# Hybrid retention and attention layer on 8 cores: the first three operands loaded by five joint transfers in place of fifteen

### What does this kernel compute?

```python
rq, rk, rv, rg, aq, ak, av = jnp.split(x @ w_in, IN_SPLITS, axis=-1)   # w_in: 1024 x 2304
...
y_ret = retention(rq, rk, rv, rg, pos)                  # 4 heads, 64-wide q/k, 128-wide v
y_att = sliding_window_sink_attention(aq, ak, av, sinks, pos)
y = jnp.concatenate([y_ret, y_att], axis=-1)
h = layer_norm(ALPHA * h + y @ w_out, ln1_g, ln1_b)
h = layer_norm(ALPHA * h + conv_ffn(h, w_up, conv_w, conv_b, w_down), ln2_g, ln2_b)
h = h + jax.nn.sigmoid(h @ w_ple_gate) * (p @ w_ple_proj)
```

### What does the change do?

The three units are interleaved in DRAM by piece, and one transfer brings the piece of all three units; it needs their slots at even distances, so `akv` moves from slot 0 to slot 4, `rg0` from slot 4 to slot 0, and `akv`, `rk`, `xw` stand in slots 4, 8, 12. SyncE issues pieces 0, 2 and 4, ScalarE pieces 1 and 3. There is one semaphore for each piece, and TensorE waits once for each, ahead of the `rk` matmuls. Unit `x0`, which follows in slot 0, now waits for the projection of `rg0` where it waited for that of `akv`.

```diff
-LEAD = ["rk", "akv"]
+LEAD = ["akv", "rk", "xw"]
-SLOT = {"akv": 0, ... "rg0": 4, ...
+SLOT = {"akv": 4, ... "rg0": 0, ...
...
+        lead_tiles = over("lead_tiles", slots[FIRST], [3, STEP, UNIT])
+        akv_in, rk_in, x_in = (lead_tiles[:, i, 0, :] for i in range(3))
...
-        lead_in = {u: [sem(f"{u}_in{j}") for j in range(len(LEAD_CUTS) - 1)] for u in ("rk", "xw", "akv")}
+        lead_in = [sem(f"lead_in{j}") for j in range(len(LEAD_CUTS) - 1)]
...
+        def lead_piece(j):
+            a, b = (WIN * k for k in LEAD_CUTS[j:j + 2])
+            return (lead_tiles[:, :, 0, a:b],
+                    lead[3 * P * a:3 * P * b].rearrange("(p u c) -> p u c", p=P, u=3))
...
-            for j in range(len(LEAD_CUTS) - 1):
-                sp.dma_start(lead_tile("rk", j), lead_part("rk", j)).then_inc(lead_in["rk"][j], 16)
-                if j % 2:
-                    sp.dma_start(lead_tile("akv", j), lead_part("akv", j)).then_inc(lead_in["akv"][j], 16)
+            for j in range(0, len(LEAD_CUTS) - 1, 2):
+                sp.dma_start(*lead_piece(j)).then_inc(lead_in[j], 16)
                 if j == 2:
                     sp.dma_start(posi[:, :], pos_in).then_inc(pos_s, 16)
                     sp.dma_start(cst_a[:, :], cst_a_in).then_inc(cst_a_s, 16)
...
             for k in range(NK):
-                lead_piece("rk", k)
-                lead_piece("xw", k)
+                if k in LEAD_CUTS:
+                    pe.wait_ge(lead_in[LEAD_CUTS.index(k)], 16)
                 ...
-                lead_piece("akv", k)
...
-            for j in range(len(LEAD_CUTS) - 1):
-                act.dma_start(lead_tile("xw", j), lead_part("xw", j)).then_inc(lead_in["xw"][j], 16)
-                if j % 2 == 0:
-                    act.dma_start(lead_tile("akv", j), lead_part("akv", j)).then_inc(lead_in["akv"][j], 16)
+            for j in range(1, len(LEAD_CUTS) - 1, 2):
+                act.dma_start(*lead_piece(j)).then_inc(lead_in[j], 16)
...
-                act.wait_ge(lead_in["rk"][j], 16)
-            copy(rk_hi, slots[SLOT["rk"]][:, :]).then_inc(rk_hi_s, 1)
+                act.wait_ge(lead_in[j], 16)
+            copy(rk_hi, rk_in).then_inc(rk_hi_s, 1)
```

More of the change, by code:

```diff
@@ L71 @@
          "x1", "x1_hi", "x2", "x2_hi", "kx", "out3", "out0", "out1", "out2"]
-LEAD = ["rk", "akv"]
+LEAD = ["akv", "rk", "xw"]
 LEAD_CUTS = (0, 1, 2, 4, 6, NK)
-SLOT = {"akv": 0, "rq": 1, "aq0": 2, "aq1": 3, "rg0": 4, "rg1": 5, "xT0": 6, "xT1": 7, "rk": 8, "rv0": 9, "rv1": 10,
+SLOT = {"akv": 4, "rq": 1, "aq0": 2, "aq1": 3, "rg0": 0, "rg1": 5, "xT0": 6, "xT1": 7, "rk": 8, "rv0": 9, "rv1": 10,
         "rk_hi": 11, "xw": 12, "xT2": 13, "x0": 0, "x1": 1, "x2": 2, "x0_hi": 3, "x1_hi": 4, "x2_hi": 5, "kx": 6, "out3": 7,
@@ L94, with build @@
 SHARED = [u for u in UNITS if u not in PREVIOUS + OTHERS + LEAD] + ["ple"]
-def build(nc, lead, xw, x_units, w_units, cst_a_in, cst_q_in, cst_b_in, small_in, pos_in, conv_in, ln2, pT_in, out):
+def build(nc, lead, x_units, w_units, cst_a_in, cst_q_in, cst_b_in, small_in, pos_in, conv_in, ln2, pT_in, out):
     fp32, f32r = mybir.dt.float32, mybir.dt.float32r
@@ L124, in build @@
         rk_hi, rk_lo = parts[SLOT["rk_hi"]][:, :], parts[SLOT["rk"]][:, :]
-        xT = slots[SLOT["xw"]][:, :].rearrange("p (k t) -> p k t", k=NK)
+        FIRST, STEP = SLOT[LEAD[0]], SLOT[LEAD[1]] - SLOT[LEAD[0]]
+        assert [SLOT[u] for u in LEAD] == [FIRST + i * STEP for i in range(3)]
+        lead_tiles = over("lead_tiles", slots[FIRST], [3, STEP, UNIT])
+        akv_in, rk_in, x_in = (lead_tiles[:, i, 0, :] for i in range(3))
+        xT = x_in.rearrange("p (k t) -> p k t", k=NK)
         cst_a, cst_b = sb("cst_a", [A_END]), sb("cst_b", [B_END])
@@ L389, in _ @@
                 mm(bank(6)[:, 0:P], ones_rms[:, :], ones_rms[:, :], start=True, stop=True)
-            rk_w, akv_w = unit("rk", (NK, 256)), unit("akv", (NK, 256))
+            rk_w, akv_w = (x.rearrange("p (k m) -> p k m", k=NK) for x in (rk_in, akv_in))
             RK_BANK = (0, 7)
-            def lead_piece(u, k):
+            for k in range(NK):
                 if k in LEAD_CUTS:
-                    pe.wait_ge(lead_in[u][LEAD_CUTS.index(k)], 16)
-            for k in range(NK):
-                lead_piece("rk", k)
-                lead_piece("xw", k)
+                    pe.wait_ge(lead_in[LEAD_CUTS.index(k)], 16)
                 for n in range(PAIRS):
@@ L1022, in _ @@
             dve.wait_ge(proj_rk, 2)
-            split_lo(rk_lo, slots[SLOT["rk"]][:, :], rk_hi).then_inc(rk_lo_s, 1)
+            split_lo(rk_lo, rk_in, rk_hi).then_inc(rk_lo_s, 1)
             dve.wait_ge(sine_s, 2)
@@ L1489, with cut @@
     units = {u: by_partition(w) for u, w in units.items()}
-    def cut(w):
-        return np.concatenate([w[:, i * WIN:j * WIN].reshape(-1) for i, j in itertools.pairwise(LEAD_CUTS)])
-    lead = a(np.concatenate([cut(units[u]) for u in LEAD]))
+    def cut(*three):
+        return np.concatenate([np.stack([w[:, i * WIN:j * WIN] for w in three], 1).reshape(-1)
+                               for i, j in itertools.pairwise(LEAD_CUTS)])
     for f in range(NF):
@@ L1523 @@
         in_maps.append({
-            "lead": lead, "xw": cut(by_partition(window.T)), "x_units": a(np.stack(x_units)), "w_units": w_units,
+            "lead": a(cut(units["akv"], units["rk"], by_partition(window.T))), "x_units": a(np.stack(x_units)), "w_units": w_units,
             "cst_a_in": cst_a, "cst_q_in": a(cst_b[:, 0:B_IDENT]), "cst_b_in": a(cst_b[:, B_IDENT:B_END]),
```

### What did one profiled run look like?

One profiled execution on the slowest core, in us unless ns is written; L12 is line 12 of the kernel. 1 busy time (PEld: TensorE's weight loads), 2 busy tenths in 40 slices (PEclk: granted clock), 3 DMA queues, 4 the chain that ended last, 5 costly groups with the idle time before them and its releaser, 6 DMA issues.

```text
span 256.0 us, 5405 instructions; the slowest of 8 cores (252.2 to 256.0 us)
## 1 busy us (share of the span) xinstructions
PE 246.1 (96%) x1852; PEld 231.3 (90%) x1852; DVE 175.5 (69%) x373; ACT 108.6 (42%) x218; POOL 3.4 (1%) x15
## 2 busy tenths in 40 slices
PE   7589999999999999999999999999999999997995
PEld 7479999789999999999989999999999999995794
DVE  0068986788798686185788568777877747887722
ACT  0213320697712119712763464465456164461221
POOL 2000020000000000000000000000000000000000
PEclk9999999999999999999999999999999999999998
DMA  4999999993047806999999899999999999800002
GB/s 111 273 341 316 328 366 303 317 351 124 0 168 211 283 0 192 285 323 355 333 326 347 302 329 291 330 342 337 335 332 343 325 339 342 305 10 3 1 0 82
DMA packets 12074, 63.99 MB, mean 250 GB/s; under 512 B 1680, under 2 KB 3344, under 8 KB 4880
## 3 DMA queue, kind: packets, MB, share of 16 engines
q1 hardware_dynamic: 10512, 61.56, 72.8%
q10 hardware_dynamic: 1536, 2.10, 2.8%
HBM read 62.73 MB, written 0.52 MB: 247 GB/s over the span
## 4 chain that ended last, share of the span: by engine, by line
PE 77%; DMA 8%; DVE 8%; issue 3%; ACT 1%; ACTq 1%; DVEq 0%; SPq 0%
PE bank L669 20%; PE bank L370 7%; PE bank L599 6%; PE bank L376 5%; PE bank L363 5%; PE bank L365 4%; PE bank L364 4%; DMA slot<-lead 4%; DMA slot<-w_units 4%; PE bank L678 3%; PE bank L690 3%; PE bank L679 3%; DVE conv_ab L1321 2%; DVE down_lo L986 2%; PE bank L403 2%
## 5 line engine op out<-in xcount | busy, mean ns | idle before, releaser
L669 PEld LDWEIGHTS bank<-hT,slot 128*128 128x128 f32 x672 | 78.4, 190 | 1.9
L669 PE MATMUL bank<-hT,slot 128*128 128x130 f32 x672 | 78.9, 275 | 0.0
L1321 DVE SCALAR_TENSOR_TENSOR conv_ab<-bank,conv,conv_ab 128x128 f32<-128x128 f32 x84 | 29.3, 349 | 18.3 <-ACT conv_ab L943 13.8
L986 DVE TENSOR_TENSOR down_lo<-slot,down_hi 128x1024 fp32r<-128x1024 f32 x22 | 26.8, 1217 | 0.2
L782 ACT ACTIVATE down_hi<-slot 128x1024 fp32r<-128x1024 f32 x22 | 23.0, 1048 | 7.8 <-DMA slot<-w_units 7.8
L943 ACT ACTIVATE conv_ab<-bank,conv 128x128 f32<-128x128 f32 x42 | 19.0, 451 | 12.4 <-PE bank L669 12.4
L782 ACT ACTIVATE part<-slot 128x512 fp32r<-128x512 f32 (+1 forms) x20 | 17.5, 876 | 10.2 <-DMA slot<-lead 8.6
L678 PE MATMUL bank<-down_hi,g_hi 128*128 128x512 f32 x44 | 19.2, 436 | 1.8 <-DVE g_hi L1337 1.8
L955 ACT ACTIVATE conv_ab<-conv_ab 128x128 f32<-128x128 f32 x22 | 6.8, 311 | 31.9 <-DVE conv_ab L1321 31.9
L986 DVE TENSOR_TENSOR part<-slot,part 128x512 fp32r<-128x512 f32 (+1 forms) x20 | 20.1, 1006 | 0.0
L370 PE MATMUL bank<-slot,slot 128*128 128x130 f32 x160 | 18.0, 275 | 0.0
(11 more groups left out here) (226 smaller groups left out, 403.3 us busy)
## 6 DMA issues: line engine op xcount, KB each, us to landing
slot<-w_units SPq DMA_DIRECT2D x48, 1024.0 KB, 12.5
slot<-x_units SPq DMA_DIRECT2D x6, 1024.0 KB, 30.1
slot<-lead SPq DMA_DIRECT2D x4, 256.0 KB, 10.4
gains<-ln SPq DMA_DIRECT2D x1, 1024.0 KB, 10.8
ple_w<-w_units SPq DMA_DIRECT2D x1, 1024.0 KB, 12.9
slot<-xw ACTq DMA_DIRECT2D x3, 256.0 KB, 10.8
slot<-lead ACTq DMA_DIRECT2D x2, 256.0 KB, 10.5
slot<-lead SPq DMA_DIRECT2D x3, 128.0 KB, 3.2
```

Source lines behind the costliest of these rows:

```text
L669: last = mm(dst, w[:, part, k, :], x[:, k, :], start=k == 0, stop=k == NK - 1)
L986: return V.tensor_tensor(dst, src, hi.bitcast(fp32), ALU.subtract)
L1321: last = V.scalar_tensor_tensor(out=c, in0=u, scalar=par[:, 2 - back:3 - back], in1=c, op0=ALU.mult, op1=ALU.add)
```

### How fast was the old version?

| what | value |
|---|---|
| time, median of 3 runs | 255.46 us (255.23 to 255.91) |
| profiled execution: its own time; its span (slowest core, core 4) | 257.53 us; 256.0 us |
| spans of cores 0 to 7 | 254.8, 255.3, 253.6, 253.6, 256.0, 252.2, 255.1, 252.5 us |
| busy shares: PE, DVE, ACT | 96%, 69%, 42% |
| PE's waits for the three first units, cores 0 to 7 | 1.4, 1.8, 1.5, 1.6, 3.2, 0.9, 2.9, 1.5 us |
| DMA at 110 to 215 us; at 58 to 70 us | share 0.99, 331 GB/s; share 0.16, 55 GB/s |

### Did it help?

Change in run time: +0.67%.

The changed kernel took 257.45 us (median of 5 runs), the kernel before 255.23 us beside it. The ratio is 1.0067, with a 95% interval of 1.0038 to 1.0096: slower by about 1.7 us of 255 us.

The account below looks back on a forecast made before the run. The prediction took TensorE's waits for the first pieces, 3.2 us on core 4, as the gain's ceiling. It counted on about 1.2 us: 255.46 - 1.2 = 254.3 us, between 252.8 and 256.2 us.

Parts of the forecast that it names:

- the price of the first piece: At the kernel's start, the first matmuls wait for 0.39 MB instead of two small pieces; up to 1.65 us is absorbed.
- the gap at 8.79 us: TensorE's 1.65 us idle on core 4 ahead of the matmuls at 8.79 us, expected to absorb the first matmuls' delay.
- in the order in which TensorE needs them: At the front, all five joint transfers are queued by about 3 us in the order of TensorE's need.
- what the gain was read from: Core 4's three waits before 13.47 us, 3.2 us in all, as ceiling; a third to two thirds gained, about 1.2 us.
- Piece 2 was to be whole near 11 to 12 us: In the first loads, piece 2 of all three units can be whole near 11 to 12 us instead of 13.4.
- fewer issues would move the bytes sooner: Until 13.4 us DMA moves only 198 GB/s, SyncE held 2.70 us in one issue; fewer issues stand in the queues.
- The later load of the input unit: `x0`, loaded later behind `rg0`, falls into a backlog of queued transfers and should cost nothing.
- a change at the front does reach the end: A front gain reaches the end: later loads wait for TensorE to free slots; DMA share is 0.16 at 58 to 70 us.
- The way to slower that was named: Pieces 2 and 3 finish together; piece 2's `rk` matmuls wait past 13.47 us, adding 1.10 us: 256.6 us; slower chance 0.17.

### Why was the prediction wrong?

**Main cause.** The forecast was 254.3 us, faster; the kernel took 257.45 us, 0.67% slower. The cause is that the joint transfers travel two at a time, one in SyncE's queue and one in ScalarE's, and TensorE can do nothing until a whole one is there. In the profiled execution pieces 0 and 1, the operands of the first two of eight k-tiles, landed 0.8 to 1.3 us apart on four cores, and the first matmul started there at 7.2 to 7.6 us instead of about 5.0 us; on the other four TensorE stood 1.5 to 2.6 us for piece 2. With all five joint transfers in one queue, and nothing else changed, every core started at 4.7 to 5.7 us and the kernel stood at 0.9991 (0.9970 to 1.0012) of the kernel before, where the changed kernel stood at 1.0067 (1.0038 to 1.0096). The mean span of the cores, over all executions, was 254.2 us in the changed kernel, 252.9 us with one queue and 252.8 to 253.0 us before. The Trainium skill (DMA: Bandwidth & Descriptors, Issuing engines are not separate DMA queues) says that transfers from the scalar, sync and gpsimd queues run on the same 16 DMA engines and interleave; on one of the late cores the two transfers issued at the same moment, which landed after 6.2 and 7.0 us, agree.

**The clock makes it dearer.** On most cores several short gaps with matmuls between them became one stretch of 1.5 to 2.6 us. On six of eight cores TensorE then ran for a few microseconds at 1.2 GHz. With 16 warm-up matmuls in place of 8 the first projection was busy 14.20 us in place of 15.83 us, in the mean of the cores; the fifteen transfers, with 8 warm-up matmuls and the slots exchanged, had 14.99 us. In the executions of the changed kernel 14 of 32 cores had a mean granted clock of 0.994 or less, in those of the kernel before 3 of 368. What the clock is worth in the total is known only by estimate: with 16 warm-up matmuls the kernel came out at 1.0041 (1.0019 to 1.0062), an interval that overlaps that of the changed kernel, as the longer warm-up itself starts the work 1.0 us later. At that warm-up the mean span was 253.8 us with joint and 253.0 us with fifteen transfers, so 0.8 us of the 1.3 us lost is the arrival of the pieces, and about 0.5 us is left for the clock.

**The step that failed** is the price of the first piece. The first matmuls would wait for a larger transfer, and "up to 1.65 us of that delay is absorbed by the gap at 8.79 us", a wait of TensorE for its second k-tile in the kernel before. The idle time did shrink, by 0.64 us in the mean against the same fifteen transfers in the new slots, but the start moved by 1.35 us and the matmul time grew by 0.84 us. I took delays of the start as exchangeable against later gaps, and gave no price to the clock, because the kernel before showed none: there even a gap of 2.7 us on core 6 left the next matmuls at full rate. A second step failed with it, that the transfers would be served "in the order in which TensorE needs them". They were issued in that order into two queues, and pieces 0 and 1 were served side by side. A third weakness lies in what the gain was read from: one core, in an execution 2.1 us longer than the median. There piece 2 was whole only at 13.47 us; on the other seven cores its last part was there by 12.2 us, so a piece 2 at 11 to 12 us had little to give them.

**What held.** Piece 2 was to be whole near 11 to 12 us: it was there at 10.9 to 11.8 us on the four cores that started early, but at about 12.2 to 12.8 us on the other four. That fewer issues would move the bytes sooner held only weakly: up to 13.4 us the mean of the cores was 209 GB/s in place of 204 GB/s, and core 1, which moved 217 GB/s in place of 125 GB/s at 5 to 7 us, had moved 87 in place of 128 GB/s before that. The last piece was there somewhat earlier, 15.8 to 17.4 us by the start of ScalarE's copy of `rk`, where it was 16.1 to 18.0 us (means 16.7 and 17.0 us). It didn't help, since TensorE lacked the first pieces and not the last. The later load of the input unit that follows in the exchanged slot cost nothing: with the slots alone exchanged the ratio was 0.9992 (0.9978 to 1.0005). And a change at the front does reach the end: in the changed kernel the core that ended the projection at 21.40 us had a span of 252.2 us, and the one that ended it at 24.23 us 255.9 us.

**The way to slower that was named** was that both queues share the engines and a joint piece makes `rk` matmuls wait for `akv`, 256.6 us. That the queues share was right, but on the wrong pieces: pieces 2 and 3 landed about 1.6 to 3 us apart, and it was pieces 0 and 1 that came nearly together, on half of the cores; it also left out the clock. That a joint wait costs was right: with the fifteen transfers kept and the waits alone joined, the ratio was 1.0027 (1.0003 to 1.0051), 0.7 us.

**Open.** In the profiled execution piece 0 took 3.5 to 3.9 us on the even cores and 6.0 to 6.4 us on the odd ones; why wasn't tried. It is not fixed to these cores: in the execution with 16 warm-up matmuls the slow ones of the first 5 us were 0, 3, 5 and 7. Nor was a kernel tried with small joint pieces and the fifteen transfers' finer waits, or one with the fifteen transfers all in one queue.

### What carries over to other kernels?

As this case shows it, the first transfers of a kernel are judged by when the first matmul can start and by how long the longest idle stretch is, not by their number or the total rate. If operands are joined into one transfer, put the joined pieces into one queue in the order of use; in two queues the second piece took bandwidth here from the one that was needed now. Read the start of every core, and the durations of its first matmuls, since the slowest core sets the time.

### What did the runs show of the hardware?

- The lower clock follows an idle stretch only sometimes. In the kernel before, 2.70 us idle on core 6 and 1.65 us on core 4 left the next matmuls at full rate; in the changed kernel 1.90 us on core 0 was followed by PEclk 0.50 and on core 6 the same 1.90 us by full rate. With 16 warm-up matmuls ahead no core of the profiled execution showed it after up to 2.52 us, and 1 of 72 cores in nine executions did by its mean granted clock.
- The granted clock in the records can miss it. Core 1 of the changed kernel shows PEclk 1.00 at 9 to 13 us while four matmuls took 2.05 and 1.91 us where 1.03 us is the full rate. The durations of like matmuls are the surer sign. The two rows of stretches of core 1:

```profile
9.00:11.00 2.00, 2.00 (x8) 1.73 (x8) 0.00 (x0) 0.00 (x0) 0.00 (x0) 1.00 1.01 325
11.00:13.00 2.00, 2.00 (x6) 1.58 (x6) 0.00 (x0) 0.00 (x0) 0.00 (x0) 1.00 0.91 288
```

- Early in the kernel the cores are not alike: in the changed kernel from 0 to 5 us the DMA engines of cores 0, 2, 4 and 6 moved 134 to 142 GB/s, those of cores 1, 3, 5 and 7 87 to 95 GB/s. With 16 warm-up matmuls it was again one core of each of the pairs 0 and 1, 2 and 3, 4 and 5, 6 and 7, but not the same ones: 86 to 99 GB/s on cores 0, 3, 5 and 7, 135 to 141 GB/s on the others. Fifteen transfers (the kernel before: 109 to 147 GB/s) and one queue (95 to 126 GB/s) showed no such split.
